# Retention input projection: the first weight pair as eight plain matmul units by token block, the second pair's block products reordered

## What was changed

The first pair is computed plainly: for each of the four blocks of 272 tokens and each of the pair's two weight blocks, one unit of 24 matmuls accumulates the whole product over 1024 inputs in one PSUM bank, and ACT copies it to the result. Units stand between the transposes of the tiles. The token sums and their splits, which in the kernel before are made tile by tile, are now made in blocks behind the tiles (GpSimd's when all units are done), and serve the second pair first, whose products run in the order `ORDER_1`. DVE makes three `rope` calls in the second pair's part; of these it made one in the first pair's part before. The ring of input tiles has three buffers instead of four, the first weights are asked for before the fourth tile, and the two tables are loaded later. The loop over pairs starts one pair of steps later.

```diff
-    XB, TP = 4, 3
+    XB, TP = 3, 3
     ORDER = (0, 1, 2, 3, 4, 5, 6)
-    ORDER_0 = (0, 2, 5, 1, 4, 3, 6)
+    ORDER_1 = (0, 2, 5, 3, 1, 4, 6)
     A11, S2, A12, S3, S1, A22, S4 = range(7)
+    A21 = S4
     B11, T2, B21, T3, T1, T4, B22 = range(7)
     SPLIT = (B11, B21, B22, T3, T1, T2, T4)
     ADDED = {T1: 1, T3: 2, T2: 3, T4: 4}
-    SLOT, SLOT_0 = (0, 1, 2, 3, 0, 1, 2), (0, 1, 2, 2, 0, 3, 1)
+    SLOT, SLOT_1 = (0, 1, 2, 3, 0, 1, 2), (0, 0, 2, 1, 2, 3, 1)
...
-        cos, sin = sb(ctx, "y1cos", [P, T], F32), sb(ctx, "y1sin", [P, T], F32)
-        junk = cos
+        junk = sums.rearrange("p a i t -> p (a i t)")
...
-                for t in range(1, XB):
-                    load_x(t)
+                load_x(1)
+                load_x(2)
                 load_raw(0)
                 for t in range(XB, NT):
                     load_x(t)
                 sp.wait_ge(raw_done, 1)
                 load_raw(1)
-                sp.wait_ge(squared, NT)
+                sp.wait_ge(s1_raw, 2)
...
-                        pe.wait_ge(*((x_hi, t - TP + 1) if t - TP < NH else (x22, t - TP - NH + 1)))
+                        pe.wait_ge(*((xa, t - TP + 1) if t - TP < NH else (s2_raw, t - TP - NH + 1)))
...
+                def unit(b, j):
+                    n, h, i = 2 * b + j, b // 2, b % 2
+                    pe.wait_ge(w_low, j + 1)
+                    pe.wait_ge(x22 if h else xa, NH if i else HB // P + 1)
+                    if n >= 2:
+                        pe.wait_ge(taken, n - 1)
+                    for kk in range(KD):
+                        half, k = kk // KH, kk % KH
+                        idx = (A21, A22)[half] if h else (A11, A12)[half]
+                        for p, (w, x) in enumerate(((first_hi, xh), (first_hi, xl), (first_lo, xh))):
+                            last = nc.tensor.matmul(bank[:, n % 2, 0:HB], w[:, 2 * j + half, k, :],
+                                                    x[:, idx, k, i * HB:(i + 1) * HB],
+                                                    start=(kk == 0 and p == 0), stop=(kk == KD - 1 and p == 2))
+                    last.then_inc(units, 1)
                 def first_pair():
+                    dma_wait(pe, ident_in, 1)
+                    for t in range(4):
+                        turn(t)
+                    unit(0, 0)
+                    turn(4)
+                    unit(0, 1)
+                    turn(5)
+                    turn(6)
+                    unit(1, 0)
+                    turn(7)
+                    unit(1, 1)
+                    turn(8)
+                    turn(9)
+                    for b in range(2, 4):
+                        for j in range(2):
+                            unit(b, j)
+                    pe.wait_ge(units, 8)
+                    pe.sem_inc(mm, 7)
+                def second_pair():
+                    operand = {S1: xs1, S2: xs2, S3: xs3, S4: xs4}
+                    for idx in ORDER_1:
+                        weights(1, idx)
+                        if idx == A11:
+                            pe.wait_ge(taken, 8)
+                            pe.wait_ge(s2_raw, NT - NH)
                         if idx == S2:
+                            pe.wait_ge(s1_done, 2)
                         if idx == S1:
+                            pe.wait_ge(c11, 2)
                         if idx == S4:
+                            pe.wait_ge(u3_done, 2)
                         for i in range(2):
+                            if idx in operand:
+                                pe.wait_ge(operand[idx], i + 1)
+                            part(1, idx, i, SLOT_1[idx])
...
+                def high_first():
+                    for j in range(2):
+                        act.wait_ge(raw_in, 32)
+                        nc.scalar.activation(first_hi[:, 2 * j:2 * j + 2, :, :],
+                                             raw[:, j, :, :].rearrange("p (h k) n -> p h k n", h=2), ACT.Copy).then_inc(w_high, 6 if j else 1)
...
                 def take(t):
                     act.wait_ge(turned, t + 1)
+                    first, second = (A11, A12) if TILES[t][0] == 0 else (A21, A22)
+                    nc.scalar.activation(xh[:, first, :, offs(t)], by_k(t)[:, 0, :, :], ACT.Copy)
+                    nc.scalar.activation(xh[:, second, :, offs(t)], by_k(t)[:, 1, :, :], ACT.Copy).then_inc(x_hi, 1)
                     if TILES[t][0] == 0:
+                        nc.scalar.activation(rawA[:, 0, :, offs(t)], by_k(t)[:, 0, :, :], ACT.Copy).then_inc(x_raw, 1)
+                def take_unit(n):
+                    b, j = n // 2, n % 2
+                    act.wait_ge(units, n + 1)
+                    nc.scalar.activation(C[0][:, j, b * HB:(b + 1) * HB], bank[:, n % 2, 0:HB], ACT.Copy).then_inc(taken, 1)
+                def high_sum(idx, i):
+                    v = (slice(None), idx, slice(None), slice(i * HB, (i + 1) * HB))
+                    nc.scalar.activation(xh[v], xr[v], ACT.Copy).then_inc(s4_hi if idx == S4 else s_hi, 1)
...
+                    if t == 2:
+                        high_first()
+                    if t in (6, 7, 8, 9):
+                        take_unit(t - 6)
+                high(1, 1, SPLIT[0:3])
+                take_unit(4)
+                high(1, 1, SPLIT[3:7])
+                act.wait_ge(s3_raw, NT - NH)
+                for i in range(2):
+                    high_sum(S3, i)
+                take_unit(5)
+                act.wait_ge(s2_raw, NT - NH)
+                for i in range(2):
+                    high_sum(S2, i)
+                take_unit(6)
+                for i in range(2):
+                    act.wait_ge(s1_raw, i + 1)
+                    high_sum(S1, i)
+                take_unit(7)
...
+                pool.wait_ge(s2_raw, NT - NH)
+                pool.wait_ge(mm, 7)
+                for i in range(2):
+                    at = slice(i * HB, (i + 1) * HB)
+                    nc.gpsimd.tensor_tensor(xr[:, S4, :, at], rawA[:, 1, :, at], xr[:, S2, :, at], ALU.subtract).then_inc(s4_raw, 1)
+                for i in range(2):
+                    at = slice(i * HB, (i + 1) * HB)
+                    pool.wait_ge(s4_hi, i + 1)
+                    nc.gpsimd.tensor_tensor(xl[:, S4, :, at], xr[:, S4, :, at], xh[:, S4, :, at], ALU.subtract).then_inc(xs4, 1)
...
+                def low_first():
+                    for j in range(2):
+                        dve.wait_ge(w_high, j + 1)
+                        nc.vector.tensor_tensor(first_lo[:, 2 * j:2 * j + 2, :, :], raw[:, j, :, :].rearrange(
+                            "p (h k) n -> p h k n", h=2), first_hi[:, 2 * j:2 * j + 2, :, :], ALU.subtract).then_inc(w_low, 6 if j else 1)
+                    dve.wait_ge(w_low, 7)
+                    dve.sem_inc(raw_done, 1)
                 def first_half(t):
+                    dve.wait_ge(*((x_hi, t + 1) if TILES[t][2] == P else (x_raw, t + 1)))
+                    nc.vector.tensor_copy(rawA[:, 1, :, offs(t)], by_k(t)[:, 1, :, :]).then_inc(raw_first, 1)
+                    dve.wait_ge(x_raw, t + 1)
+                    nc.vector.tensor_tensor(xl[:, A11:A12 + 1:A12 - A11, :, offs(t)], by_k(t),
                                             xh[:, A11:A12 + 1:A12 - A11, :, offs(t)], ALU.subtract).then_inc(xa, 1)
                 def second_half(t):
                     n, first = t - NH + 1, rawA[:, 0, :, offs(t - NH)]
                     a21, a22 = by_k(t)[:, 0, :, :], by_k(t)[:, 1, :, :]
                     dve.wait_ge(x_hi, t + 1)
+                    nc.vector.tensor_tensor(xl[:, A21, :, offs(t)], a21, xh[:, A21, :, offs(t)], ALU.subtract)
+                    nc.vector.tensor_tensor(xl[:, A22, :, offs(t)], a22, xh[:, A22, :, offs(t)], ALU.subtract).then_inc(x22, 1)
                     nc.vector.tensor_tensor(xr[:, S3, :, offs(t)], first, a21, ALU.subtract).then_inc(s3_raw, 1)
                     dve.wait_ge(s3_raw, n)
                     nc.vector.tensor_tensor(xr[:, S2, :, offs(t)], a22, xr[:, S3, :, offs(t)], ALU.subtract).then_inc(s2_raw, 1)
+                def block(idx, i):
+                    return slice(None), idx, slice(None), slice(i * HB, (i + 1) * HB)
+                def add_first(i):
+                    nc.vector.tensor_tensor(xr[block(S1, i)], xr[block(S2, i)], rawA[block(0, i)], ALU.add).then_inc(s1_raw, 1)
+                def low_sum(idx, i, done, n):
+                    v = block(idx, i)
+                    dve.wait_ge(s_hi, n)
+                    nc.vector.tensor_tensor(xl[v], xr[v], xh[v], ALU.subtract).then_inc(done, 1)
...
+                def second_pair():
+                    take_c11(1, 0, 1, 2)
+                    low_sum(S1, 0, xs1, 5)
+                    low_sum(S1, 1, xs1, 6)
+                    add_weights(2, 0)
+                    low(2, 0, SPLIT[0:3])
+                    take_u2(1, 5, 0)
+                    take_u3(1, 5, 1)
+                    take_u4(1, 6, 2)
+                    take_c22(1, 1, 6, 2)
+                    take_c21(1, 1, 3, 3)
```

(112 more changed lines are left out.)

41 lines of the change are left out of this document (2 added, 39 removed).

## What the kernel has to compute

```python
def rmsnorm(x, g):
    return (_rms(x) * g.astype(jnp.float32)).astype(x.dtype)

def retention_layer(h, s0, pos, w_in, head_norm, w_out):
    proj = h @ w_in                      # h = rmsnorm(x, ret_norm)
    q = proj[..., :qk]; k = proj[..., qk:2 * qk]
    ...
    q = rope(q, pos)
    k = rope(k, pos) * (RET_DK ** -0.5)
```

## Baseline

| | before |
|---|---|
| median of 3 runs | 2280.13 us |
| profiled execution, own time | 2280.4 us |
| its span | 2278.5 us |
| PE busy | 2093.8 us, 92% of the span |
| DVE busy | 1270.1 us, 56% |
| ACT busy | 857.3 us, 38% |
| POOL (GpSimd) busy | 385.6 us, 17% |

### Its profile

How to read it: one execution, slowest core, us unless ns; L and a number is a source line. 1 busy time by engine, 2 the same in 40 slices (tenths; PEclk the granted TensorE clock), 3 DMA queues, 4 the chain that set the end, 5 groups by cost and what they waited for, 6 DMA issues and landing times. The chain is left out here.

```text
span 2278.5 us, 42078 instructions
## 1 busy us (share of the span) xinstructions
PE 2093.8 (92%) x14126; PEld 1901.5 (83%) x14126; DVE 1270.1 (56%) x1912; ACT 857.3 (38%) x1905; POOL 385.6 (17%) x572
## 2 busy tenths in 40 slices
PE   3999999999689888999788999999999999957998
PEld 3999999999467665788588999999999999855886
DVE  7899655665234336332134767575857677663331
ACT  6212221332222224332244545454545545463331
POOL 1000000000112211000000434342434334330000
PEclk8999999999899999999989999999999999988999
DMA  4233333321778788434252233333333333265340
GB/s 146 75 97 114 109 102 100 105 100 67 221 225 245 216 239 303 139 114 127 67 135 61 74 82 84 91 80 80 89 89 85 83 90 87 67 201 152 113 125 28
DMA packets 423238, 273.94 MB, mean 120 GB/s; under 512 B 116433, under 2 KB 389041, under 8 KB 423017
## 3 DMA queue, kind: packets, MB, share of 16 engines
q1 hardware_dynamic: 374902, 242.77, 37.0%
q10 hardware_dynamic: 48144, 28.76, 4.1%
HBM read 184.59 MB, written 86.88 MB: 119 GB/s over the span
## 5 line engine op out<-in xcount | busy, mean ns | idle before, releaser
L1424 PE MATMUL p3acc_ps<-xn2hi,p3whi 128*128 128x272 f32 x1536 | 462.8, 301 | 20.5 <-DVE xn2lo L2138 14.3
L1424 PE MATMUL p3acc_ps<-xn2lo,p3whi 128*128 128x272 f32 x1536 | 447.1, 291 | 0.0
L1424 PE MATMUL p3acc_ps<-xn2hi,p3wlo 128*128 128x272 f32 x1536 | 447.0, 291 | 0.0
L246 PE MATMUL p1ps<-x1hi,w1hi 128*128 128x272 f32 x1344 | 391.0, 291 | 4.2 <-DVE y1out L527 4.2
L246 PE MATMUL p1ps<-x1hi,w1lo 128*128 128x272 f32 x1344 | 390.4, 290 | 0.0
L246 PE MATMUL p1ps<-x1lo,w1hi 128*128 128x272 f32 x1344 | 389.4, 290 | 0.0
L1424 PEld LDWEIGHTS p3acc_ps<-xn2hi,p3whi 128*128 128x128 f32 x1536 | 293.8, 191 | 21.9 <-DVE xn2lo L2138 14.5
L1424 PEld LDWEIGHTS p3acc_ps<-xn2lo,p3whi 128*128 128x128 f32 x1536 | 294.0, 191 | 0.2
L1424 PEld LDWEIGHTS p3acc_ps<-xn2hi,p3wlo 128*128 128x128 f32 x1536 | 293.4, 191 | 0.0
L246 PEld LDWEIGHTS p1ps<-x1hi,w1hi 128*128 128x128 f32 x1344 | 255.4, 190 | 4.4 <-issue 4.4
L246 PEld LDWEIGHTS p1ps<-x1hi,w1lo 128*128 128x128 f32 x1344 | 255.7, 190 | 0.0
(11 more groups left out here) (287 smaller groups left out, 4066.9 us busy)
## 6 DMA issues: line engine op xcount, KB each, us to landing
ret_proj<-y1out SPq DMA_DIRECT2D x48, 544.0 KB, 2.7
w1raw<-in_ret_w_in SPq DMA_DIRECT2D x48, 512.0 KB, 4.9
p3raw<-in_ssm_w_in SPq DMA_DIRECT2D x48, 512.0 KB, 4.3
r_vg<-ret_proj SPq DMA_DIRECT2D x64, 256.0 KB, 3.6
r_sin<-in_state_ret SPq DMA_DIRECT2D x32, 512.0 KB, 5.9
out_ret_sample<-r_sout ACTq DMA_DIRECT2D x32, 512.0 KB, 5.9
s_cr<-sums SPq DMA_DIRECT2D x64, 256.0 KB, 3.3
r_qk<-ret_proj SPq DMA_DIRECT2D x64, 128.0 KB, 2.3
```

The lines of the kernel that those rows point to most:

```text
L246: last = nc.tensor.matmul(bank[:, 2 * at + i, 0:HB], w[s][:, idx, k, :], x[:, idx, k, i * HB:(i + 1) * HB], start=(k == 0 and j == 0), sto ...
L1424: last = nc.tensor.matmul(pr_ps[:, n % 2, 0:TB], wt[:, j % 2, k, :], x[:, k, b * TB:(b + 1) * TB], start=(k == 0 and i == 0), stop=(k == K ...
```

## Measured

Run time stayed within half a per cent, down by 0.18%.

The changed kernel took 2276.71 us (median of 20 runs, 2272.95 to 2285.10), the kernel before 2280.55 us (median of 20, 2277.82 to 2284.46). The ratio is 0.9982, with a 95% interval of 0.9976 to 0.9988: 4.1 us faster, 2.7 to 5.5 by the interval. That lies in the forecast range, and in the class "within 0.2%" (chance 0.31), not in the likelier "faster by over 0.2%" (0.62). The profiled execution took 2274.97 us, its span is 2273.2 us.

What follows compares the result with a forecast made beforehand. PE waits on DVE and ACT in the first 85 us, then runs without a gap. Slot free near 97.5 us plus 1 to 2 for restart: 105 - 99 = 6 to 7 us ahead, hence 2273.8 us, range 2267 to 2280.

Steps and rivals of the forecast that it cites:

- The anchor before: Take of the last block freeing PE's slot: 83.3 us for the first pair, plus 20.7 and 1.2, about 105 us.
- The units: First pair: 192 matmuls instead of 168, 2.8 us more, starting near 22 us, the last taken at 60 to 63 us.
- The chain behind the sixth product: Second pair: sixth product ends near 79 us; with three ropes 10.1 + 8.2 = 18.3 us follow, slot free near 97.5.
- The wait for the slot: Second pair's last-block take: PE stands some 12 us with three ropes ahead of it, against 4.2 us before.
- The restart: PE after its wait for the slot: a longer slow stretch adds 1 to 2 us.
- The step that missed: From the second pair on PE runs without a gap, so a shift in that stream's start reaches the end nearly whole.

## Review

### Why the prediction was near in the stage and too large at the end

The main cause of the outcome: the first pair, made of plain products that need no sums, fills PE's gaps between the transposes (264 matmuls and transposes instead of 96 from 20 to 60 us; PE's waits for scaled tiles fall from 35.8 to 17.4 us), so that the second pair starts at 58.3 us instead of 76.4, 18.1 us earlier. Then DVE, which takes the products out of PSUM, gives most of that back. Its three ropes (the turning of finished results, six passes each) stand ahead of the take that frees a PSUM slot; PE stands 11.7 us for it, then runs 4.9 us at half clock. 8.9 of the 18.1 us are left at that take, 6.6 us at the end of the projection stage, and 4.1 us (2.7 to 5.5) in the timed whole. With the plain units moved behind the transposes the kernel took 2286.6 us, 5.0 slower than before; with the take moved ahead of the ropes it took 2273.2 us, 6.8 us faster than before by the ratio, and the stage ended 4.5 us earlier than in the changed kernel.

The forecast was 2273.8 us, 6.3 us faster than the 2280.1 us known then. The measured 2276.7 us is 4.1 us faster.

- **The anchor before.** The forecast had the slot of the second pair free near 105 us in the kernel before; the take started at 105.30 and ended at 106.0. A pair costs 21.05 us on PE, not 20.7: 22 pairs lie between the takes at 105.30 and 568.4 us. Within it a product took 3.0 us (24 matmuls at 0.125 us), not 2.8: a window's count also holds the matmuls that only reach into it, so 34 in 4 us is too many.
- **The units.** They were to be taken out of PSUM by 60 to 63 us. They were by 58.2, and the pair behind them started at 58.3, where the forecast sum implies 61.3.
- **The chain behind the sixth product.** Its end was forecast near 79 us, and the slot free 18.3 us later, at 97.5. The product ended at 76.7 us and the slot was free at 97.1, 20.4 later. (The forecast calls the sixth product before "S1's" as well; in the old order it is that of S3, at the same place.) The extra 2 us are DVE running late: its passes that split the token sums took 4.75 and 6.57 us for two instead of 2.5 while GpSimd ran, and the take of the sixth product, due at 76.7, started at 79.3; from there the chain took 17.8 us. With GpSimd's passes, and ACT's two that go with them, left out, the wait of the last product went away and the slot's take came 1.65 us earlier, 2.6 counted from the pair's start. The early start and the late chain cancelled, so that 97.5 came out by luck.
- **The wait for the slot.** Forecast "some 12 us", measured 11.7. Forecast cause, three ropes ahead of the take: with two of them left out the wait was 2.1 us and the stage ended 8.3 us earlier. With all three moved behind the take this wait was gone, but PE stood 7.1 us at the next sum instead.
- **The restart.** A longer slow stretch was to cost 1 to 2 us more. The lead fell from 8.9 to 6.6 us over the third pair, by 2.3: in the kernel before the slow stretch lay ahead of the 105 us point and was already in it, so the whole of the new one counts and not only its excess. The lead at the take was larger than the forecast 7.5, and so 6.6 us lies in the forecast 6 to 7: luck again, as two terms missed in opposite directions.
- **The step that missed** is that a shift "should reach the end nearly whole". Of 6.6 us at the stage's end, 5.3 were left in the profiled span and 4.1 in the timed ratio, so the time was 2276.7 us and not 2273.8. The step from 5.3 to 4.1 is inside the interval (2.7 to 5.5); the forecast 6.3 us is outside it. The size of the loss is not firm: a second profile of the kernel before ended the stage 1.5 us later than the first. Behind the stage's last take the span was 1711.4 us in the changed kernel, against 1710.1 and 1710.2 us in two profiles of the kernel before. The changed kernel's state-space stage, one of the later ones, took 2.4 us longer (833.8 against 831.4), its other stretches 1.1 us less. That stage took 833.0 to 833.8 us in all five kernels with the plain first pair, and 831.3 to 831.5 us in three profiles without it. It isn't a matter of the shift being swallowed in proportion: the kernel with the units behind the transposes came into the rest 3.6 us late and left it 7.9 us late. With one more pair of steps written out in the old kernel the state-space stage kept its 831.5 us, but the whole rest took 1713.0 us. The cause is not settled.

On GpSimd, the Trainium skill's "SBUF — State Buffer" (section "Who interferes with whom") says that a DVE instruction with two SBUF inputs contends with a GpSimd instruction that reads SBUF, and that one with a single SBUF input does not. The trace agrees: in the same stretch the split with both inputs in SBUF took up to 3.6 us instead of 1.3, and the take with one input in PSUM, at 65.84 us beside GpSimd's pass, kept its 0.71 us. On the clock, the Trainium skill's "TensorE: Matmul & The Clock Gate" (section "What's actually happening") says that the array's clock has two levels, the lower one being the state of an idle engine. The rows agree: 0.50 in the later part of PE's 11.7 us wait and for 4.9 us after it.

### What to carry to other kernels

When work is moved to an earlier point of an engine that is not the bottleneck, look at what else that engine has in its queue ahead of the one instruction that frees a buffer: here three ropes, 12.8 us of work, stood before a 0.72 us take for which PE waited 11.7 us. Put the freeing instruction first, but expect only part of it back: 12.5 us at the take were 4.5 us at the end of the stage, as DVE had no slack and PE stood 7.1 us at the next sum; in the timed runs the two kernels are not clear of each other (6.8 us faster than before, 4.3 to 9.4, against 4.1, 2.7 to 5.5). A plain product with more matmuls can be the better one at the start of a kernel, where PE has gaps and the sums that the cheaper scheme needs would be on the path, provided that its pieces stand in those gaps: with the same pieces behind the transposes the kernel was 5.0 us slower than before.

### What the runs showed of the hardware that was not expected

- DVE's passes slow down when GpSimd's stand beside them and both work on SBUF alone: a split pass of 1.28 us took up to 3.63 us, and over 5.5 and 6.3 us of GpSimd passes DVE lost about 6.3 us (4.75 + 6.57 - 2 x 2.5). The stage ended only 2.4 us earlier, counted from the second pair's start, with GpSimd's passes and ACT's two left out.
- PE's clock fell to half after a wait of only 2.1 us (with two ropes left out), and stayed there for some 3.4 us; after 11.7 us it stayed for 4.9 us. The 2.6 us wait at 76.7 us of the changed kernel was followed by a granted clock of 1.00. The length of the wait alone doesn't tell what the restart costs.
- Eight profiles of seven kernels with the same code behind the changed stage differ by up to 4.3 us in what follows it (1710.1 to 1714.4 us). The stretch from the last take to the next projection's first matmul alone differs by as much (346.8 to 351.1 us). The 20 timed runs of the changed kernel spread over 12 us, as much as three times the effect measured.
